# Post-norm, next pre-norm and first matmuls interleaved across sub-layer boundaries of a decoder trunk

## The diff under test

The post-norm of a sub-layer is no longer made at its end, but kept as pending and made in `boundary` of the next one: post-norm and pre-norm of column group 0, post-norm of the others, three units of the next sub-layer's matmuls on group 0, pre-norm of the others, the rest of the head. An FFN holds its first four gate-up strips and goes through them group by group; the mixer splits its token blocks off as units. The last two strips of a down or output projection are worked column group by column group, with both slots held. What is computed stays the same.

```diff
-    def prenorm(l, gi, NT):
-        for nt, (off, w) in enumerate(NT):
-            rs, rsr = rms_rstd([(X[:, c, off:off + w], XR[c][nt]) for c in range(8)], CB_O1024, 128, 128, w)
-            for c in range(8):
-                stt(H[:, c, off:off + w], X[:, c, off:off + w], gvec(l, gi, c), rs[:, 0:w], ALU.mult, ALU.mult,
-                    [XR[c][nt], rsr, prmR], [HR[c][nt]])
-
-    def postnorm_residual(l, gi, half, NT):
-        for nt, (off, w) in enumerate(NT):
-            rs, rsr = rms_rstd([(dv(c, off, w), DR[c][nt]) for c in range(8)], CB_O1024, 128, 128, w)
-            for c in range(8):
-                if half:
-                    g = gh[:, l, 0 if gi == 1 else 1, c:c + 1]
-                    gr = ghR
-                else:
-                    g = gvec(l, gi, c)
-                    gr = prmR
-                stt(dv(c, off, w), dv(c, off, w), g, rs[:, 0:w], ALU.mult, ALU.mult, [DR[c][nt], rsr, gr], [DR[c][nt]])
-            for c in range(8):
-                tt(X[:, c, off:off + w], X[:, c, off:off + w], dv(c, off, w), ALU.add, [XR[c][nt], DR[c][nt]], [XR[c][nt]])
+    def pre_nt(l, gi, nt, off, w):
+        rs, rsr = rms_rstd([(X[:, c, off:off + w], XR[c][nt]) for c in range(8)], CB_O1024, 128, 128, w)
+        for c in range(8):
+            stt(H[:, c, off:off + w], X[:, c, off:off + w], gvec(l, gi, c), rs[:, 0:w], ALU.mult, ALU.mult,
+                [XR[c][nt], rsr, prmR], [HR[c][nt]])
+
+    def post_nt(l, gi, half, nt, off, w):
+        rs, rsr = rms_rstd([(dv(c, off, w), DR[c][nt]) for c in range(8)], CB_O1024, 128, 128, w)
+        for c in range(8):
+            if half:
+                g = gh[:, l, 0 if gi == 1 else 1, c:c + 1]
+                gr = ghR
+            else:
+                g = gvec(l, gi, c)
+                gr = prmR
+            stt(dv(c, off, w), dv(c, off, w), g, rs[:, 0:w], ALU.mult, ALU.mult, [DR[c][nt], rsr, gr], [DR[c][nt]])
+        for c in range(8):
+            tt(X[:, c, off:off + w], X[:, c, off:off + w], dv(c, off, w), ALU.add, [XR[c][nt], DR[c][nt]], [XR[c][nt]])
+
+    pending = [None]
+
+    def boundary(l, gi, NT, head, n_before=3):
+        post = pending[0]
+        pending[0] = None
+        off0, w0 = NT[0]
+        if post is not None:
+            post_nt(post[0], post[1], post[2], 0, off0, w0)
+        pre_nt(l, gi, 0, off0, w0)
+        if post is not None:
+            for nt in range(1, len(NT)):
+                post_nt(post[0], post[1], post[2], nt, NT[nt][0], NT[nt][1])
+        for u in head[:n_before]:
+            u()
+        for nt in range(1, len(NT)):
+            pre_nt(l, gi, nt, NT[nt][0], NT[nt][1])
+        for u in head[n_before:]:
+            u()
+
...
     def ffn(l, i, NT):
-        prenorm(l, 0 if i == 0 else 4, NT)
-        for f in range(22):
+        def gu_unit(f, st, sr, nt):
+            off, w = NT[nt]
+            bg, bgr = bankGU.next()
+            bu, bur = bankGU.next()
+            for kc in range(8):
+                mm(bg[:, 0:w], st[:, kc, 0:128], H[:, kc, off:off + w], kc == 0, kc == 7, [sr, HR[kc][nt]], [bgr])
+            for kc in range(8):
+                mm(bu[:, 0:w], st[:, kc, 128:256], H[:, kc, off:off + w], kc == 0, kc == 7, [sr, HR[kc][nt]], [bur])
+            sg, sgr = f32pool.next()
+            act(sg[:, 0:w], bg[:, 0:w], AF.Silu, [bgr], [sgr])
+            tt(actv(f, off, w), bu[:, 0:w], sg[:, 0:w], ALU.mult, [bur, sgr], [AR[f][nt]])
+
+        def dn_unit(c, st, sr, nt):
+            off, w = NT[nt]
+            bd, bdr = bankD.next()
+            for f in range(22):
+                mm(bd[:, 0:w], st[:, f, :], actv(f, off, w), f == 0, f == 21, [sr, AR[f][nt]], [bdr])
+            act(dv(c, off, w), bd[:, 0:w], AF.Copy, [bdr], [DR[c][nt]])
+
+        NH = NSLOT_A
+        hs = [wA.get(("gu", l, i, f), held=f) for f in range(NH)]
+        head = [(lambda f=f: gu_unit(f, hs[f][0], hs[f][1], 0)) for f in range(NH)]
+        boundary(l, 0 if i == 0 else 4, NT, head)
+        for nt in range(1, len(NT)):
+            for f in range(NH):
+                gu_unit(f, hs[f][0], hs[f][1], nt)
+        for f in range(NH, 22):
             st, sr = wA.get(("gu", l, i, f))
-            for nt, (off, w) in enumerate(NT):
-                bg, bgr = bankGU.next()
-                bu, bur = bankGU.next()
-                for kc in range(8):
-                    mm(bg[:, 0:w], st[:, kc, 0:128], H[:, kc, off:off + w], kc == 0, kc == 7, [sr, HR[kc][nt]], [bgr])
-                for kc in range(8):
-                    mm(bu[:, 0:w], st[:, kc, 128:256], H[:, kc, off:off + w], kc == 0, kc == 7, [sr, HR[kc][nt]], [bur])
-                sg, sgr = f32pool.next()
-                act(sg[:, 0:w], bg[:, 0:w], AF.Silu, [bgr], [sgr])
-                tt(actv(f, off, w), bu[:, 0:w], sg[:, 0:w], ALU.mult, [bur, sgr], [AR[f][nt]])
-        for c in range(8):
+            for nt in range(len(NT)):
+                gu_unit(f, st, sr, nt)
+        for c in range(6):
             st, sr = wB.get(("dn", l, i, c))
-            for nt, (off, w) in enumerate(NT):
-                bd, bdr = bankD.next()
-                for f in range(22):
-                    mm(bd[:, 0:w], st[:, f, :], actv(f, off, w), f == 0, f == 21, [sr, AR[f][nt]], [bdr])
-                act(dv(c, off, w), bd[:, 0:w], AF.Copy, [bdr], [DR[c][nt]])
-        postnorm_residual(l, 1 if i == 0 else 5, True, NT)
+            for nt in range(len(NT)):
+                dn_unit(c, st, sr, nt)
+        s6 = wB.get(("dn", l, i, 6))
+        s7 = wB.get(("dn", l, i, 7), held=1)
+        for nt in range(len(NT)):
+            dn_unit(6, s6[0], s6[1], nt)
+            dn_unit(7, s7[0], s7[1], nt)
+        pending[0] = (l, 1 if i == 0 else 5, True)
 
...
-        prenorm(l, 2, NT)
...
-        for blk in blocks:
+
+        def tm_block(blk):
...
+        head = [(lambda b=b: tm_block(b)) for b in range(4)]
+        boundary(l, 2, NT, head, n_before=3)
+        for blk in blocks[4:]:
+            tm_block(blk)
...
+        def mo_unit(c, st, sr, nt):
+            off, w = NT[nt]
+            bd, bdr = bankD.next()
+            ops = [(st[0:64, h, :], yav(h, off, w), YAR[h][nt]) for h in range(4)]
+            ops += [(st[0:64, 4 + h, :], ybv(h, off, w), YBR[h][nt]) for h in range(8)]
+            ops += [(st[:, 12 + cc, :], ycv(cc, off, w), YCR[cc][nt]) for cc in range(2)]
+            for i, (lh, rh, rr) in enumerate(ops):
+                mm(bd[:, 0:w], lh, rh, i == 0, i == len(ops) - 1, [sr, rr], [bdr])
+            act(dv(c, off, w), bd[:, 0:w], AF.Copy, [bdr], [DR[c][nt]])
+        for c in range(6):
             st, sr = wB.get(("mo", l, c))
-            for nt, (off, w) in enumerate(NT):
-                bd, bdr = bankD.next()
-                ops = [(st[0:64, h, :], yav(h, off, w), YAR[h][nt]) for h in range(4)]
-                ops += [(st[0:64, 4 + h, :], ybv(h, off, w), YBR[h][nt]) for h in range(8)]
-                ops += [(st[:, 12 + cc, :], ycv(cc, off, w), YCR[cc][nt]) for cc in range(2)]
-                for i, (lh, rh, rr) in enumerate(ops):
-                    mm(bd[:, 0:w], lh, rh, i == 0, i == len(ops) - 1, [sr, rr], [bdr])
-                act(dv(c, off, w), bd[:, 0:w], AF.Copy, [bdr], [DR[c][nt]])
-        postnorm_residual(l, 3, False, NT)
+            for nt in range(len(NT)):
+                mo_unit(c, st, sr, nt)
+        s6 = wB.get(("mo", l, 6))
+        s7 = wB.get(("mo", l, 7), held=1)
+        for nt in range(len(NT)):
+            mo_unit(6, s6[0], s6[1], nt)
+            mo_unit(7, s7[0], s7[1], nt)
+        pending[0] = (l, 3, False)
 
...
+        flush_post(NT)
```

More of the change, by code:

```diff
@@ L555, in build, with flush_post @@
+    def flush_post(NT):
+        post = pending[0]
+        pending[0] = None
+        if post is not None:
+            for nt, (off, w) in enumerate(NT):
+                post_nt(post[0], post[1], post[2], nt, off, w)
     bankGU = Rot(pb[0:4])
@@ L694, in mixer @@
                 tt(vta(blk, 0, P, 0, 256), t2[0:P, 0:256], gsg[0:P, :], ALU.mult, [t2r, gsgR], [VAR[blk]])
-        if bail(1):
-            return
+        head = [(lambda b=b: tm_block(b)) for b in range(4)]
+        boundary(l, 2, NT, head, n_before=3)
+        for blk in blocks[4:]:
+            tm_block(blk)
         for kv in range(2):
@@ L1021, in mixer @@
             return
-        for c in range(8):
-            st, sr = wB.get(("mo", l, c))
-            for nt, (off, w) in enumerate(NT):
-                bd, bdr = bankD.next()
-                ops = [(st[0:64, h, :], yav(h, off, w), YAR[h][nt]) for h in range(4)]
-                ops += [(st[0:64, 4 + h, :], ybv(h, off, w), YBR[h][nt]) for h in range(8)]
-                ops += [(st[:, 12 + cc, :], ycv(cc, off, w), YCR[cc][nt]) for cc in range(2)]
-                for i, (lh, rh, rr) in enumerate(ops):
-                    mm(bd[:, 0:w], lh, rh, i == 0, i == len(ops) - 1, [sr, rr], [bdr])
-                act(dv(c, off, w), bd[:, 0:w], AF.Copy, [bdr], [DR[c][nt]])
-        postnorm_residual(l, 3, False, NT)
```

(5 more changed lines are left out.)

## The computation

```python
def rms_norm(x, g):
    xf = x.astype(jnp.float32)
    y = xf * lax.rsqrt(jnp.mean(xf * xf, axis=-1, keepdims=True) + EPS)
    return (y * g.astype(jnp.float32)).astype(x.dtype)

def swiglu(x, w_gu, w_down):
    gate, up = jnp.split(x @ w_gu, 2, axis=-1)
    return (jax.nn.silu(gate) * up) @ w_down

def half_ffn(x, g_pre, g_post, w_gu, w_down):
    return x + 0.5 * rms_norm(swiglu(rms_norm(x, g_pre), w_gu, w_down), g_post)

# D_MODEL 1024, D_FF 2816, DEPTH 4
for l in range(DEPTH):
    g = norm_g[l]
    xp = half_ffn(xp, g[0], g[1], w_ffn_gu[l, 0], w_ffn_down[l, 0])
    mp, ... = mixer_prompt(rms_norm(xp, g[2]), ...)
    xp = xp + rms_norm(mp, g[3])
    xp = half_ffn(xp, g[4], g[5], w_ffn_gu[l, 1], w_ffn_down[l, 1])
    # xs, the samples, goes the same way with mixer_sample
```

## Baseline

| | |
|---|---|
| time, median of 2 runs | 8519.68 us (8308.56 and 8730.79) |
| profiled execution's own time | 8308.56 us |
| its span, slowest core | 8307.0 us |
| PE / PEld busy | 6610.4 us (80%) / 2864.2 us (34%) |
| DVE busy | 3126.3 us (38%) |
| ACT busy | 2084.2 us (25%) |
| POOL busy | 993.9 us (12%) |
| TensorE clock granted, mean | 0.786 |
| chain that ended last | PE 64%, DVE 21%, issue 7%, DMA 4%, ACT 3% |

### Its profile

The page is one execution under the profiler, slowest core; times in us unless marked ns, Lnnn a source line. Parts: engine busy times, 40 slices in busy tenths (PEclk is TensorE's granted clock), DMA queues, the critical chain, the costliest instruction groups (busy, mean ns, idle before and its releaser), DMA issues.

```text
span 8307.0 us, 91400 instructions; the slowest of 8 cores (8251.5 to 8307.0 us)
## 1 busy us (share of the span) xinstructions
PE 6610.4 (80%) x31416; PEld 2864.2 (34%) x31416; DVE 3126.3 (38%) x4511; ACT 2084.2 (25%) x3885; POOL 993.9 (12%) x1117
## 2 busy tenths in 40 slices
PE   7668997688967987679776798867889668896587
PEld 3322433233432333324333243332334323343233
DVE  2363133732154333541335423254331463314732
ACT  1232213222232122221222212232222322214221
POOL 1001110011100111012100011100111001110011
PEclk9765998579975998659886598875889757898578
DMA  7412763046711654128641165511557105572045
GB/s 80 45 15 28 73 63 34 7 48 58 74 18 17 61 58 51 15 23 78 95 48 27 17 64 51 58 29 13 54 51 71 29 6 48 54 72 28 3 41 66
DMA packets 1262910, 367.27 MB, mean 44 GB/s; under 512 B 1189240, under 2 KB 1258112, under 8 KB 1262336
## 3 DMA queue, kind: packets, MB, share of 16 engines
q0 software_dynamic: 1250960, 333.26, 41.2%
q1 hardware_dynamic: 11504, 28.16, 1.0%
HBM read 684.70 MB, written 17.97 MB: 85 GB/s over the span
## 4 chain that ended last, share of the span: by engine, by line
PE 64%; DVE 21%; issue 7%; DMA 4%; ACT 3%; DVEq 0%; SPq 0%; ACTq 0%; POOL 0%; POOLq 0%
PE p L500 63%; DVE sb_t L919 5%; DVE sb_t L521 4%; DVE sb_H L509 3%; DVE sb_X L506 3%; DMA sb_t<-w_gu 2%; DVE sb_t L506 2%; DMA sb_t<-w_dn 2%; ACT sb_t L503 1%; DVE sb_D L509 1%; DVE sb_H L506 1%; ACT L503 1%; DVE sb_t L509 1%; ACT sb_D L503 0%; DVE sb_ACT L509 0%
## 5 line engine op out<-in xcount | busy, mean ns | idle before, releaser
L500 PE MATMUL p<-sb_H,sb_t 128*128 128x512 bf16 (+5 forms) x18560 | 3759.4, 365 | 257.3 <-ACT sb_ACT L503 113.8
L500 PEld LDWEIGHTS p<-sb_H,sb_t 128*128 128x128 bf16 (+2 forms) x18560 | 1668.4, 104 | 2318.9 <-issue 805.5
L500 PE MATMUL p<-sb_ACT,sb_t 128*128 128x512 bf16 (+2 forms) x8000 | 1661.7, 367 | 61.5 <-DMA sb_t<-w_dn 27.2
L521 DVE RECIPROCAL sb_t<-sb_t 128x512 f32<-128x512 f32 (+1 forms) x180 | 501.1, 2784 | 2315.8 <-ACT sb_t L503 2315.8
L506 DVE TENSOR_TENSOR sb_ACT<-p,sb_t 128x512 bf16<-128x512 f32 (+1 forms) x880 | 515.7, 598 | 1966.9 <-PE p L500 1966.7
L500 PE MATMUL p<-sb_t,sb_cb 128*128 128x512 bf16 (+4 forms) x1496 | 684.9, 516 | 569.0 <-ACT sb_t L503 547.3
L503 ACT ACTIVATE sb_t<-p 128x512 f32<-128x512 f32 (+3 forms) x1012 | 513.8, 508 | 2224.8 <-PE p L500 2215.8
L500 PEld LDWEIGHTS p<-sb_ACT,sb_t 128*128 128x128 bf16 (+1 forms) x8000 | 679.9, 101 | 1028.9 <-issue 366.3
L118 POOL DMA_DIRECT2D sb_t<-w_gu x704 | 615.3, 876 | 2940.8 <-DMA sb_t<-w_gu 1882.1
L503 ACT ACTIVATE sb_D<-p 128x512 f32<-128x512 f32 (+5 forms) x632 | 325.9, 524 | 1981.0 <-PE p L500 1980.8
L500 PEld LDWEIGHTS p<-sb_t,sb_cb 128*128 128x128 bf16 (+2 forms) x1496 | 179.6, 121 | 1037.9 <-issue 1027.1
(11 more groups left out here) (91 smaller groups left out, 2480.9 us busy)
## 6 DMA issues: line engine op xcount, KB each, us to landing
sb_t<-w_gu POOLq DMA_DIRECT2D x704, 256.0 KB, 5.0
sb_t<-w_dn POOLq DMA_DIRECT2D x128, 704.0 KB, 8.2
sb_t<-w_in POOLq DMA_DIRECT2D x64, 512.0 KB, 6.1
sb_X<-xT SPq DMA_DIRECT2D x16, 512.0 KB, 11.6
sb_t<-w_out POOLq DMA_DIRECT2D x128, 64.0 KB, 2.6
sb_t<-w_out POOLq DMA_DIRECT2D x64, 128.0 KB, 3.0
yT<-sb_X SPq DMA_DIRECT2D x16, 512.0 KB, 3.4
o_ks<-ck SPq DMA_DIRECT2D x4, 992.0 KB, 6.7
```

The lines of the kernel that those rows point to most:

```text
L500: k.I("pe", lambda e: e.matmul(out, lhsT=lhsT, rhs=rhs, start=start, stop=stop), reads=reads, writes=writes)
L521: k.I("dve", lambda e: e.reciprocal(out=out, in_=out), reads=writes, writes=writes, out=out)
```

## Forecast, written ahead of the run

Bound by TensorE where it has work, and by a serial VectorE chain at each sub-layer boundary. 8308 - 140 + 150 + 80 + 20 + 10 = 8428, so 8430 us, range 8290 to 8540 us.

## On the chip

The edit cost 5.7% of the run time.

The changed kernel is slower: the ratio of its time to the time before is 1.0568, with a 95% interval of 1.0478 to 1.0659; on the 8308 us from which the forecast starts that is 8780 us. The profiled execution took 8832.57 us. Executions of either kernel differ by some per cent because half of the cores are at times granted a lower clock (here cores 4 to 7, 0.772 against 0.783), which does not belong to the change, so cores 0 to 3 are read here, except where the slowest core is named.

The account below looks back on a forecast made before the run.

Parts of the forecast that it names:

- the gain at the boundaries: At 14 boundaries into an FFN, nearly three units run ahead of the second group's H, 10 us each: -140 us.
- the cost of the held gate-up strips: With the four gate-up slots held longer, their loads lose lead: +10 us.
- The tail: Down and output projections: no fetch ahead of next first strip, +150 us; strip 7 wanted sooner, +80 and +20 us.
- Mixer boundaries: At 8 mixer boundaries, block chains go before the second pre-norm, parameter work before the post-norm: about 0.
- The faster side of the forecast: Boundaries keep TensorE at upper clock, 15 us more at all 22; loads hide half their cost: 7970 us; chance 0.12.

## Review

### Why the prediction was wrong

The prediction was 8430 us, 1.5% slower, from 260 us of costs and 140 us of gain, in a range of 8290 to 8540 us. The measured ratio is 1.057, about 470 us and so 8780 us. The direction was right, the size was not. Two terms of the sum failed: the gain at the boundaries, which was not there, and the cost of the held gate-up strips, which was put at 10 us.

The main cause of the longer time is that weight strips arrive late, since the change holds their slots longer. (A strip is one load's share of a weight, a slot its place in SBUF, a unit one strip's matmuls on one column group, and H the normed input of a sub-layer.) In the changed kernel TensorE waited 227 us for down strips where it had waited 26, 85 us for gate-up strips and 30 us for output strips, 316 us more in all. The four phases in which it waits grew by 459 us; part of the rest is the lower clock that TensorE was granted behind a stall (about 3 us for one stall, shown in the last section). The tail of the change alone (the last two down or output strips worked column group by column group), put into the kernel before, cost 280 us. With the tail undone and two gate-up strips held instead of four, the deferred norms still in place, 395 of the 474 us were gone (median core 8739 to 8344 us, 8265 before).

**The tail: right in mechanism, nearly right in size.** I said that holding the last slot ends the fetch ahead of the next first down strip (10 us for 15 FFNs, +150 us) and that strip 7 is wanted 5 us too early (+80 us, and +20 us for output projections). Alone, the tail cost 147, 97 and 31 us. In the full change the first gap cost 190 us. GpSimd and TensorE, changed kernel, core 1, the second FFN:

```profile
928.90 2.69 POOL L118 DMA_DIRECT2D sb_t<-w_dn  x2
```

```profile
914.73 7.29 PE L500 MATMUL p<-sb_H,sb_t 128*128 128x512 bf16 x33
```

The first down strip is now issued behind the last gate-up load, at 928.90, when the gate-up matmuls have ended (914.73 + 7.29 = 922.02), and the down matmuls start at 938.64, after 16.62 us of idle time. With the tail alone the load goes out 4.4 us behind the end of the gate-up matmuls, where it is 6.9 us here, and the idle time is 13.89 us: the held gate-up strips put the queue further behind. The gap of a second FFN in tile 0 is 4.6 us before, about 19 us with the tail alone and 26 us in the full change; in a first FFN it is about 12 and 13 us. So 10 us for each FFN is an average of two cases.

**Held gate-up slots: mis-sized at +10 us, measured +141 us.** I looked at two column groups. Tile 1 has a third of 64 columns, the units go group by group, and the first slot comes free only after both wide groups. Then the four strips' short third units take hardly any time, and the fifth strip's load has just been issued. GpSimd and TensorE, changed kernel, core 1, tile 1:

```profile
5038.02 0.87 POOL L118 DMA_DIRECT2D sb_t<-w_gu  x1 [90.07 <-PE p L500]
5043.09 1.75 POOL L118 DMA_DIRECT2D sb_t<-w_gu  x2 [4.20 <-DMA sb_t<-w_gu]
```

```profile
5037.93 1.37 PE L500 MATMUL p<-sb_H,sb_t 128*128 128x64 bf16 x40 [0.31 <-DVE sb_ACT L506]
5047.65 27.59 PE L500 MATMUL p<-sb_H,sb_t 128*128 128x512 bf16 x155 [8.36 <-DMA sb_t<-w_gu]
```

The load goes out at 5038.02 and TensorE wants it at once. It idles 8.36 us and then runs at half clock for some 5 us, and the phase is 11.6 us longer in each FFN of tile 1: 93 us over its 8 FFNs, and 48 us more in tile 0. With two strips held the phases took 2056 us, those of before. With three (and six banks) they took 29 us more than before, all of it in tile 1.

**The boundary's gain: -140 us forecast, +15 us measured at these 14 boundaries, and +14 us at two more that I had left out.** This was the largest error. I said that the second group's post-norm goes off the way to the first gate-up matmul, 13.6 us. That matmul did come 10.8 us earlier, 26.9 us after the post-norm's statistics where it had been 37.7 us. Then I counted nearly three units of lead (10 us) and gave almost nothing for the second group's H coming later, as VectorE's total is unchanged. Its total is unchanged, but its idle time is not: it waited three times for another engine inside the chain. VectorE in the changed kernel, core 1:

```profile
1047.62 3.35 DVE L521 RECIPROCAL sb_t<-sb_t 128x512 f32<-128x512 f32 x1 [2.45 <-ACT sb_t L503]
...
1074.27 0.69 DVE L506 TENSOR_TENSOR sb_ACT<-p,sb_t 128x512 bf16<-128x512 f32 x1 [3.03 <-PE p L500]
1078.76 3.35 DVE L521 RECIPROCAL sb_t<-sb_t 128x512 f32<-128x512 f32 x1 [3.80 <-ACT sb_t L503]
```

H of the second group was read 57.77 us after the post-norm's statistics began, against 46.43 us before, 11.3 us later. The three idle times (9.3 us; before there was none between the same two points) and the three products that now stand ahead of the second pre-norm (2.0 us) are that lateness. It can be compared with the lead on TensorE, one unit being 3.45 us, for every number of units and banks that was run. The table gives us for each boundary, against the kernel before; the lead and the lateness are those of core 1 at the boundary behind the second FFN, the measured columns are means over 7 boundaries of the median core.

| kernel | lead | H later by | count | measured, tile 0 | tile 1 |
|---|---|---|---|---|---|
| changed, four banks | 3 units, 10.35 | 11.34 | +1.0 | +1.5 | +0.4 |
| changed, six banks | 3 units, 10.35 | 6.14 | -4.2 | -4.1 | -7.3 |
| three strips held, six banks, tail undone | 2 units, 6.9 | 6.14 | -0.8 | -0.6 | -2.6 |
| two strips held, four banks, tail undone | 1 unit, 3.45 | 6.35 | +2.9 | +2.9 | +1.0 |

In tile 0 the count and the measurement agree within 0.5 us in all four. In tile 1 each is 1 to 3 us better; there the 64-column group's norms go off the way too, but no run takes this apart. So 5.2 us of the lateness are banks: gate-up results had four, two units' worth, and they are freed by products that stand in VectorE's order behind the second group's post-norm, so the third unit waited. With six banks the boundaries into FFNs took 94 us less in all, 78 us under the kernel before at the 14: somewhat over half of the 140 us was there to be had, and with three strips held 22 us of it. The Trainium skill, "Perfetto Trace Analysis", in the section on the tensor engine instruction, says that ScalarE and VectorE work strictly in order; the trace agrees, with products ready but behind the post-norm.

The first FFN of each tile has no post-norm to hide. The new order still puts three units ahead of its second pre-norm, and it took 11 us more in tile 0 and 4 us more in tile 1. The forecast had nothing for these two.

**Mixer boundaries: 0 forecast, -11 us measured.** The number was right, in part by luck. My reason, that the blocks' chains in front of the second pre-norm are themselves what is waited for, was not tested. With the tail undone and two strips held the same boundaries took 14 us more than before, and TensorE waited 18.7 us there for the mixer's parameters (`w_sgu`): the load of the first output strip, issued ahead again, stands in front of theirs in GpSimd's queue, as in the kernel before, but the parameters are now wanted ahead of the post-norm.

**Restoring the fetch ahead in the changed kernel** closed the first gap (267 to 77 us) and gained only 104 us of span. The load that waits for its slot blocks the parameter loads of the next mixer, for which TensorE then waited 75.9 us. The Trainium skill, "DMA: Bandwidth & Descriptors", in the section on the anatomy of a DMA, says that a semaphore wait is made on the issuing sequencer, before dispatch; the trace agrees, as nothing behind the waiting load was issued.

What stays open: some 80 us of the 474 remain with the tail undone and two strips held. The phases put 49 us at boundaries into FFNs (29 us at the 14, 20 us at the first FFNs of the tiles), 17 us in down phases and 14 us at mixer boundaries. For the 14 boundaries the table's last row accounts in tile 0; for the rest no run changed one thing alone.

### What to carry to other kernels

A new order of units changes how long each weight slot is held; for each slot, note when its last reader ends and when the next load's first reader begins, in every tile shape, the one with a short column group too. Work that is put ahead on TensorE gains its own length less the time by which the next group's input comes later, so both have to be priced, with the idle times inside the chain and not only its busy time. A lead on TensorE is only as long as the banks allow, and these come free when the engine that reads them reaches that instruction in its order. An ahead-of-time load that waits for a slot at the head of a queue holds up every load behind it, so the place in the queue is part of the cost.

### What the runs showed of the hardware that was not expected

A stall of TensorE cost more than its idle time. In the windows view of the changed kernel, core 1, after each window come its length, busy times by engine (TensorE's first, with its number of matmuls), granted clock, DMA share and GB/s. These are the windows behind the 8.36 us in which TensorE waited for a gate-up strip:

```profile
5047.00:5052.00 5.00, 4.35 (x11) 1.59 (x12) 0.00 (x0) 0.57 (x1) 1.38 (x2) 0.50 0.43 42
5052.00:5056.00 4.00, 4.00 (x17) 1.58 (x16) 0.69 (x1) 0.03 (x1) 0.37 (x1) 0.80 1.32 126
5056.00:5060.00 4.00, 4.00 (x34) 2.11 (x33) 0.86 (x2) 0.82 (x2) 1.75 (x2) 1.00 0.10 10
```

The clock was 0.50, the lower of its two levels (1.2 GHz), until 5052, and back at 1.00 by 5056. By my estimate from these rows that is about 3 us of work lost (half of 5 us and a fifth of 4 us), and with the 8.4 us of idle time it makes the 11.6 us by which the phase grew.

The boundary is no better in this respect than it was. The faster side of the forecast rested on a boundary that keeps TensorE at its upper clock. Just ahead of the first unit of the lead the changed kernel had the lower level, as the kernel before had (second row), and the first units ran in part at it:

```profile
1041.00:1052.00 11.00, 8.49 (x16) 1.67 (x16) 8.45 (x10) 9.71 (x17) 0.00 (x0) 0.50 0.00 0
990.00:1010.00 20.00, 7.58 (x14) 1.47 (x14) 19.90 (x29) 9.30 (x16) 0.00 (x0) 0.51 0.00 0
1056.00:1060.00 4.00, 3.71 (x10) 1.20 (x11) 3.90 (x3) 1.88 (x2) 0.00 (x0) 0.58 0.00 0
```

The first and third rows are of the changed kernel, core 1; the second is of the kernel before, core 1.

Then a size: with its gate-up strips held through both wide groups, a strip load of two 256 KB transfers reached TensorE 9.6 us after its issue (5038.02 to 5047.65), while the profile's page gives 5.1 us from issue to landing for one. The second transfer was issued at 5043.09, behind the first one's landing, because the kernel makes it wait: both halves write the one slot, and the program counts a slot as a whole. So a strip costs about two landings. Whether the two could be in flight together, and how much of the 141 us that would give back, was not run.
